# Attention body blocks of a two-layer decoder kernel: scores of the next pair ahead of the transposes of the last pair

## The chip, the core and the metric

The kernel runs on one core of one Trainium2 chip. The time is device microseconds (us) of one execution on that core; of several executions the median is given. The core has a matrix engine (TensorE; the profile calls its matmuls PE and its weight loads PEld), a vector engine (VectorE, DVE), an activation engine (ScalarE, ACT), GpSimd (POOL) and the queue that issues DMAs (SyncE, SP). Each engine runs its own list of instructions in order, and they meet only at semaphores: an instruction waits until a counter has reached a value, and others raise it when they end. TensorE writes to PSUM, which has eight banks of 512 fp32 numbers in each of 128 partitions.

## The reference

The whole network is an mLSTM layer, a gated ConvFFN, a shared K/V projection, a dilated attention layer, a second ConvFFN and a final norm, over 256 tokens of 1024 features. The change is in the attention layer, which is, cut to its core:

```python
def dilated_group(q, k, v, bias, win, dil):          # three groups: (128,1), (512,4), (2048,16)
    ...                                              # residue classes, current + previous block
    s = jnp.einsum('bnqrhe,bnkrhe->bnrhqk', qb, kc).astype(jnp.float32) * (dh ** -0.5) + bias
    s = jnp.where(valid, s, -jnp.inf)
    m = jnp.max(s, axis=-1, keepdims=True)
    p = jnp.exp(s - m)
    l = jnp.sum(p, axis=-1)
    o = jnp.einsum('bnrhqk,bnkrhe->bnrhqe', p.astype(vc.dtype), vc).astype(jnp.float32) / l[..., None]
    lse = m[..., 0] + jnp.log(l)
    ...

def dilated_attention_layer(x, k_sh, v_sh, norm_g, w_q, w_out, rel_bias):
    q = (rmsnorm(x, norm_g) @ w_q).reshape(Bsz, S, N_GROUPS, B_HEADS, B_HEAD_DIM)
    ...
    w = jax.nn.softmax(jnp.stack(lses), axis=0)      # the three groups of a head are merged
    out = jnp.sum(w[..., None] * jnp.stack(outs), axis=0)[:, :S]
    return out.astype(x.dtype).reshape(Bsz, S, B_HEADS * B_HEAD_DIM) @ w_out
```

k_sh and v_sh come from rmsnorm(x) @ w_kv. There are 16 heads of 64 features, in three groups.

## The kernel before

Every projection is computed in units of 256 output columns. A unit's fp32 weights are loaded to raw (SP), split by ACT into a rounded part whi (`hi`, L530) and by DVE or POOL into the rest wlo (`lo`, L925 or L483), and TensorE makes three matmuls for each of 8 slices of the 1024 input features. A unit has two output tiles of 128, called (j, 0) and (j, 1), so one tile is 24 matmuls of 256 columns into one PSUM bank.

The 16 heads are worked in four head blocks of four heads. The function `block` on each engine writes one: three times inside a loop (`last` False, the body blocks, which the change touches) and once behind it with an order of its own (`last` True, untouched). A body block has nine units, j = 0 to 8: q, k, q, k, v, v, v of this block and q, k of the next. Their results take turns in PSUM banks 0, 1 and 2. Before TensorE begins a tile it waits on ev_done until the tile three before it has been read out of its bank by DVE (`evac`, which is L1422 for q, L1427 for k and L1430 for v; for v ACT has first written the rounded part, L809).

The softmax work of the block runs between the tiles. It has eight steps s = 0 to 7, one for each head and half of the queries, taken in pairs. For step s:

- TensorE makes the scores (`scores(t)` makes the pair 2t, 2t+1; L1746; 64-row matmuls, one head in the upper and one in the lower half of the array) into bank 3 + s mod 3;
- DVE adds the bias and takes the maximum, writes SB (`biased`, L1306 and L1307) and negates the maximum (L1313);
- ACT takes the exponential in place with its sum (`soft`, L793), DVE inverts the sum (`inverse`, L1319), ACT scales (`normed`, L800);
- TensorE transposes the four 128x128 pieces of SB (`turned(s)`, L1757) into bank 6 or 7;
- ACT writes the rounded part PT (`p_hi`, L816) and DVE the rest (`p_lo`, L1325).

SB has two places and banks 6 and 7 are two, so `biased(s)` waits on tr_done for the transposes of s-2. `mixed(c)` (L1784 to L1792) multiplies the probabilities by V for two heads each.

The order is written out by hand on each engine. On TensorE `tile(4+t, 0)` stops after 12 of its 24 matmuls and calls `both_steps(t)` there; `tile(4+t, 1)` follows. After `tile(7, 1)` comes `mixed(0)`, then tile (8, 0) with the transposes of the last pair in its middle. DVE goes, for t = 1 to 3: p_lo(2t-2), biased(2t), biased(2t+1), inverse(2t), p_lo(2t-1), inverse(2t+1), evac(3+t, 1), half a `lo`, evac(4+t, 0). ACT goes: p_hi(2t-2), p_hi(2t-1), soft(2t), v_hi(3+t, 1), soft(2t+1), normed(2t), normed(2t+1), v_hi(4+t, 0), hi. One such stretch is called round t below.

Of the kernel before, what the change touches and what calls it, by code (L numbers as in the profile page):

```python
# [92 lines left out]
def build(nc, xT, vectors, b_if, a_w_in, a_w_out, w_kv, b_w_q, b_w_out, rel_bias, f_w_up,  # L93
          f_w_down, onehot, mask, group, out):
    ctx = ExitStack()
    with ctx:
# [238 lines left out]
        def score_out(s):  # L335

            return bank[3 + s % 3][:, :]
# [1122 lines left out]
        def _(pe):  # L1460
# [118 lines left out]
            for u in range(2, 12):  # L1579
                t = 2 * u  # L1580
# [139 lines left out]
            def block(i, step, last):  # L1720
# [4 lines left out]
                def tile(j, c, midway=None):  # L1725
                    tile_of(n0 + j, i, step, hb * 18 + (E_QKV + 2 * (2 + j)), 2 + j, c,
                            BODY[j][0], midway=midway)

                def scores(t):

                    hp, tt = divmod(t, 2)
                    if t == 0:

                        pe.wait_ge(ev_done, hb * 18 + (E_QKV + 12))
                    else:
                        pe.wait_ge(smax_done, hb * 8 + (2 * t - 1))
                    for g in range(NG):
                        for j in range(2):
                            rows = slice(j * DH, (j + 1) * DH)
                            ps = score_out(2 * t + j).rearrange("p (b k) -> p b k", b=4)  # L1740
                            keys = KT[rows, g, hp, :].rearrange("p (b k) -> p b k", b=NT)
                            if g == 0:
                                ps = ps[:, 0:2, :] if tt else ps[:, 0:4:3, :]
                            else:
                                ps, keys = ps[:, g + tt, :], keys[:, tt, :]
                            mm = t_.matmul(ps, QT[rows, g, hp, tt * P:(tt + 1) * P], keys,  # L1746
                                           start=True, stop=True)
                            if g == NG - 1:
                                mm.then_inc(sc_done, 1)

                def turned(s):

                    pe.wait_ge(p_done, hb * 8 + (s + 1))
                    if s >= 2:
                        pe.wait_ge(ptlo_done, hb * 8 + (s - 1))
                    for b, to in enumerate((0, 3, 1, 2) if head_of(s)[1] else (0, 1, 2, 3)):
                        mm = t_.transpose(turned_bank(s)[:, to * P:(to + 1) * P],  # L1757
                                          SB[:, s % 2, b * P:(b + 1) * P], ident[:])
                    mm.then_inc(tr_done, 1)

                def mixed(c, midway=None):


                    pe.wait_ge(ptlo_done, hb * 8 + (4 * c + 4))
                    if c == 0:

                        pe.wait_ge(ev_done, hb * 18 + (E_QKV + 18))

                    def weights(h, kt, g):

                        return Vs[:, kt, g, h, :, :].rearrange("p a e -> p (a e)")

                    def both(h):

                        return bank[PV_BANK[h]][:, :].rearrange("p (a q) -> p a q", a=2)

                    for h in (2 * c, 2 * c + 1):
                        if h == 1 and midway:
                            midway()
                        if c == 0:  # L1780
                            pe.wait_ge(smax_done, hb * 8 + (6 + h))
                        elif h == 3:
                            pe.wait_ge(alo_done, hb * HB + 1)
                        t_.matmul(both(h), weights(h, 0, 0),  # L1784
                                  PT[:, :, h, 0, :, :].rearrange("p a b q -> p a (b q)"),
                                  start=True, stop=False)
                        for g in range(1, NG):
                            for tt in range(NT):
                                t_.matmul(both(h)[:, :, tt * P:(tt + 1) * P], weights(h, tt, g),  # L1789
                                          PT[:, :, h, g, tt, :], start=False, stop=False)  # L1790
                        for part in range(2):
                            mm = t_.matmul(pv_out(h, slice(0, P)), weights(h, 1, 0),  # L1792
                                           PT[:, part, h, 3, :, :].rearrange("p b q -> p (b q)"),
                                           start=False, stop=part == 1)
                        mm.then_inc(pv_done, 1)
# [21 lines left out]
                if not last:  # L1817


                    def both_steps(t):  # L1820

                        if t:
                            turned(2 * t - 2)
                            turned(2 * t - 1)
                        if t < 4:
                            scores(t)

                    for t in range(4):
                        tile(4 + t, 0, lambda: both_steps(t))
                        if t < 3:  # L1830
                            tile(4 + t, 1)
                    tile(7, 1)
                    mixed(0)
                    tile(8, 0, lambda: both_steps(4))
                    tile(8, 1)
                    mixed(1)
                    return
# [77 lines left out]
```

## Time and profile before

| | |
|---|---|
| median of 3 runs | 757.89 us (757.81 to 758.04) |
| profiled execution | 757.89 us, of which the span of the trace is 756.1 us |
| granted TensorE clock over the span | 0.996 of full speed |
| PE busy | 747.4 us, 99% of the span |
| DVE / ACT / POOL busy | 534.8 / 456.0 / 225.3 us (71%, 60%, 30%) |
| the three body blocks | about 305 to 491 us, one every 62.0 us |

Busy time is the time in which an engine had at least one instruction under way. The profile draws each matmul with its latency, so neighbours overlap: a 256-column matmul is shown as 0.28 us and the next starts 0.11 to 0.12 us later. What counts for the time is the distance between starts. A line of the timeline with x8 or x12 merges so many instructions.

### The profile page before, as it was taken

What the parts mean: (1) busy time and instruction counts of PE and PEld (TensorE: products, weight loads), DVE (VectorE), ACT (ScalarE), POOL (GpSimd) and SP (SyncE); (2) the same over time, 40 slices, a digit from 0 to 9 for tenths busy, and PEclk for the clock granted to TensorE, in tenths of its full rate; (3) what the DMA queues carried; (4) which work ended last, traced back from release to release, by engine and by line L of the source; (5) the groups of instructions that cost most, each with busy time, mean ns of one, the idle gap of its engine ahead of it and who ended that gap; (6) DMA issues with size and microseconds to landing.
All of it is one profiled execution on the core that took longest, in us unless ns stands there. A gap on an engine that the chain in (4) does not pass through costs nothing.

```text
span 756.1 us, 16968 instructions
## 1 busy us (share of the span) xinstructions
PE 747.4 (99%) x6448; PEld 736.5 (97%) x6448; DVE 534.8 (71%) x1000; ACT 456.0 (60%) x602; POOL 225.3 (30%) x186
## 2 busy tenths in 40 slices
PE   9999999999999999999999999999999999999996
PEld 9999999999999999999999999999999999999996
DVE  6976877888888465466846746756788888888452
ACT  7754658566665556368457547736867566665452
POOL 2352256222233323330222222220214222233320
PEclk9999999999999999999999999999999999999998
DMA  9764365656554756953573394193455656554731
GB/s 283 232 196 146 112 223 167 210 181 218 170 176 145 234 183 200 295 170 116 172 230 123 128 277 151 55 293 123 158 165 170 210 180 218 170 179 143 235 111 55
DMA packets 140301, 136.24 MB, mean 180 GB/s; under 512 B 3825, under 2 KB 139201, under 8 KB 140260
## 3 DMA queue, kind: packets, MB, share of 16 engines
q1 hardware_dynamic: 129620, 130.43, 53.5%
q10 hardware_dynamic: 10640, 5.25, 2.7%
q8 instruction: 27, 0.44, 0.2%
q14 instruction: 14, 0.11, 0.1%
HBM read 134.54 MB, written 1.13 MB: 179 GB/s over the span
## 4 chain that ended last, share of the span: by engine, by line
PE 95%; DVE 2%; ACT 1%; issue 1%; POOL 0%; POOLq 0%; DVEq 0%
PE bank L1465 15%; PE bank L1466 15%; PE bank L1467 15%; PE banks L1467 9%; PE banks L1465 9%; PE banks L1466 9%; PE bank L1712 3%; PE bank L1714 3%; PE bank L1713 3%; PE banks L1746 2%; PE banks L1757 2%; PE bank L1499 1%; PE bank L1501 1%; PE bank L1500 1%; PE banks L1789 1%
## 5 line engine op out<-in xcount | busy, mean ns | idle before, releaser
L483 POOL TENSOR_TENSOR wlo<-raw,whi 128x512 fp32r<-128x512 f32 x162 | 212.0, 1341 | 481.1 <-ACT whi L530 481.1
L530 ACT ACTIVATE whi<-raw 128x2048 fp32r<-128x2048 f32 (+2 forms) x126 | 234.7, 1863 | 180.7 <-PE bank L1467 94.2
L925 DVE TENSOR_TENSOR wlo<-raw,whi 128x1024 fp32r<-128x1024 f32 x162 | 196.4, 1250 | 8.9 <-ACT whi L530 8.2
L1465 PE MATMUL bank<-xsA,whi 128*128 128x256 f32 x528 | 147.1, 279 | 0.0
L1467 PE MATMUL bank<-xsA,wlo 128*128 128x256 f32 x528 | 145.9, 276 | 0.0
L1466 PE MATMUL bank<-xsA,whi 128*128 128x256 f32 x528 | 145.8, 276 | 0.0
L1465 PE MATMUL bank<-xsB,whi 128*128 128x256 f32 x480 | 133.7, 279 | 0.3 <-DVE wlo L925 0.3
L1467 PE MATMUL bank<-xsB,wlo 128*128 128x256 f32 x480 | 132.6, 276 | 0.0
L1466 PE MATMUL bank<-xsB,whi 128*128 128x256 f32 x480 | 132.6, 276 | 0.0
L1465 PEld LDWEIGHTS bank<-xsA,whi 128*128 128x128 f32 x528 | 99.1, 188 | 0.6 <-DVE cb L1217 0.5
L1466 PEld LDWEIGHTS bank<-xsA,whi 128*128 128x128 f32 x528 | 99.1, 188 | 0.1
L1467 PEld LDWEIGHTS bank<-xsA,wlo 128*128 128x128 f32 x528 | 99.1, 188 | 0.0
L1465 PE MATMUL banks<-hs,whi 128*128 128x256 f32 x352 | 97.2, 276 | 0.0
L1466 PE MATMUL banks<-hs,whi 128*128 128x256 f32 x352 | 97.2, 276 | 0.0
L1467 PE MATMUL banks<-hs,wlo 128*128 128x256 f32 x352 | 97.2, 276 | 0.0
L1465 PEld LDWEIGHTS bank<-xsB,whi 128*128 128x128 f32 x480 | 90.1, 188 | 1.6 <-DVE cb L1217 0.5
L1466 PEld LDWEIGHTS bank<-xsB,whi 128*128 128x128 f32 x480 | 90.1, 188 | 0.0
L1467 PEld LDWEIGHTS bank<-xsB,wlo 128*128 128x128 f32 x480 | 90.1, 188 | 0.0
L1467 PEld LDWEIGHTS banks<-hs,wlo 128*128 128x128 f32 x352 | 66.1, 188 | 0.0
L1466 PEld LDWEIGHTS banks<-hs,whi 128*128 128x128 f32 x352 | 66.1, 188 | 0.0
L1465 PEld LDWEIGHTS banks<-hs,whi 128*128 128x128 f32 x352 | 66.1, 188 | 0.0
L1712 PE MATMUL bank<-whi,xsA 128*128 128x256 f32 x192 | 55.5, 289 | 0.0
(213 smaller groups left out, 1560.4 us busy)
## 6 DMA issues: line engine op xcount, KB each, us to landing
raw<-in_f_w_up SPq DMA_DIRECT2D x44, 1024.0 KB, 5.1
raw<-in_w_kv SPq DMA_DIRECT2D x24, 1024.0 KB, 6.1
raw<-in_f_w_down SPq DMA_DIRECT2D x16, 1024.0 KB, 5.1
raw<-in_b_w_q SPq DMA_DIRECT2D x12, 1024.0 KB, 5.1
raw<-in_a_w_in SPq DMA_DIRECT2D x10, 1024.0 KB, 5.8
raw<-in_f_w_down SPq DMA_DIRECT2D x8, 768.0 KB, 4.9
Bi<-bias_by_distance ACTq DMA_DIRECT2D x16, 320.0 KB, 7.5
raw<-in_a_w_out SPq DMA_DIRECT2D x4, 1024.0 KB, 5.4
```

The lines of the kernel that those rows point to most:

```text
L483: o = g.tensor_tensor(wlo[s][:, ka:kb, :], raw[s][:, ka * CW:kb * CW] .rearrange("p (k c) -> p k c", c=CW), whi[s][:, ka:kb, :].bitcast(F3 ...
L530: o = a.activation(whi[s][:, k0:k1, :], raw[s][:, k0 * CW:k1 * CW] .rearrange("p (k c) -> p k c", c=CW), ACT.Copy)
L925: v.tensor_tensor(wlo[s][:, ka:kb, :], raw[s][:, ka * CW:kb * CW].rearrange("p (k c) -> p k c", c=CW), whi[s][:, ka:kb, :].bitcast(F32), A ...
L1465: t_.matmul(ps, hi_w, hi_x, start=first, stop=False)
L1466: t_.matmul(ps, hi_w, lo_x, start=False, stop=False)
L1467: return t_.matmul(ps, lo_w, hi_x, start=False, stop=last)
L1499: t_.matmul(ps, xs[:, k, 0, cs], whi[s][:, kk, :], start=first, stop=False)
L1712: t_.matmul(ps, xs[:, k, 0, cs], whi[s][:, k, :], start=first, stop=False)
L1713: t_.matmul(ps, xs[:, k, 0, cs], wlo[s][:, k, :], start=False, stop=False)
L1714: mm = t_.matmul(ps, xs[:, k, 1, cs], whi[s][:, k, :], start=False, stop=last)
L1746: mm = t_.matmul(ps, QT[rows, g, hp, tt * P:(tt + 1) * P], keys, start=True, stop=True)
L1757: mm = t_.transpose(turned_bank(s)[:, to * P:(to + 1) * P], SB[:, s % 2, b * P:(b + 1) * P], ident[:])
```

## The change

In the middle of tile (4+t, 0) of a body block, `both_steps(t)` issued the transposes of pair 2t-2, 2t-1 and then the scores of pair 2t, 2t+1. Now it issues the scores first and the transposes behind them. For t = 0 there are no transposes and for t = 4 no scores, so the order differs at t = 1, 2, 3 of each of the three body blocks: nine places. No instruction and no wait is added or removed; the waits stand with the instructions they belong to.

```diff
                     def both_steps(t):
 
+                        if t < 4:
+                            scores(t)
                         if t:
                             turned(2 * t - 2)
                             turned(2 * t - 1)
-                        if t < 4:
-                            scores(t)
```

TensorE, body block, the middle of tile (4+1, 0), which is round 1. Banks 6 and 7 take the transposes, banks 3 to 5 the scores.

```order
 L1714 MATMUL bank<-whi_56,xsA 128x256
 L1707 REGISTER_ALU
-L1753 ISA [waits lo_done0]
+L1736 ISA [waits lo_done0]
+L1746 MATMUL banks<-KT,QT 128x256 [waits smax_done]
+L1746 MATMUL banks<-KT,QT 128x256
+L1746 MATMUL banks<-KT,QT 128x128 x4
 L1757 MATMUL banks<-ident,SB 128x128 [waits p_done]
 L1757 MATMUL banks<-ident,SB 128x128 x3
```

The six score matmuls stand ahead of the eight transposes. The same at rounds 2 and 3.

TensorE, the end of the same hunk: what stood behind the transposes and is gone from there.

```order
 L1757 MATMUL banks<-ident,SB 128x128 [waits p_done]
 L1757 MATMUL banks<-ident,SB 128x128 x3
-L1746 MATMUL banks<-KT,QT 128x256 [waits smax_done]
-L1746 MATMUL banks<-KT,QT 128x256
-L1746 MATMUL banks<-KT,QT 128x128 x4
 L1712 MATMUL bank<-whi_56,xsA 128x256
 L1713 MATMUL bank<-wlo_61,xsA 128x256
```

The tile's second half now follows the transposes instead of the scores.

DVE, body block, round 2, the same before and now: Vs is what evac of a v tile writes, PT what p_lo writes, SB what biased writes.

```order
L1325 TENSOR_TENSOR PT<-banks,PT 128x4x128 [waits pthi_done]
L1299 REGISTER_ALU
L1306 MEMSET carry 128x1 [waits tr_done,bi_in2,sc_done]
L1307 ISA SB,mxx<-banks,Bi 128x512
...
L1325 TENSOR_TENSOR PT<-banks,PT 128x4x128 [waits pthi_done]
L1319 RECIPROCAL linv<-lsum 128x1 [waits exp_done]
L1429 REGISTER_ALU [waits w_used0]
L1430 SCALAR_TENSOR_TENSOR Vs<-bank,rstd,Vs 128x4x64 [waits vhi_done]
```

Nothing moved on DVE, ACT, POOL or SP.

## Rows read from the trace of the kernel before

**Rows 1.** The page's first part: busy us, share of the span, instructions.

```profile
PE 747.4 (99%) x6448; PEld 736.5 (97%) x6448; DVE 534.8 (71%) x1000; ACT 456.0 (60%) x602; POOL 225.3 (30%) x186
```

**Rows 2.** Waits of PE: engine line waited for, us in total, times, longest.

```profile
PE banks L1533 <- POOL ones L459: 1.1, 1, 1.1
PE banks L1864 <- DVE acc L952: 0.8, 1, 0.8
PE banks L1875 <- DVE rstd L1451: 0.6, 1, 0.6
PE bank L1465 <- DVE wlo L925: 0.3, 1, 0.3
```

**Rows 3.** Timeline of PE, round 1: start us, duration us, line, operands, count.

```profile
335.30 0.28 PE L1714 MATMUL bank<-whi,xsA 128*128 128x256 f32 x1
335.42 1.04 PE L1757 MATMUL banks<-ident,SB 128*128 128x128 f32 x8
336.38 1.15 PE L1746 MATMUL banks<-KT,QT 64*128 64x256 f32 x12
337.46 0.39 PE L1712 MATMUL bank<-whi,xsA 128*128 128x256 f32 x1
```

**Rows 4.** Timeline of PE, round 0: scores right behind a tile's matmul.

```profile
328.37 0.28 PE L1714 MATMUL bank<-whi,xsA 128*128 128x256 f32 x1
328.58 1.15 PE L1746 MATMUL banks<-KT,QT 64*128 64x256 f32 x12
```

**Rows 5.** Timeline of PE, middle of tile (8, 0): transposes without scores.

```profile
360.53 1.04 PE L1757 MATMUL banks<-ident,SB 128*128 128x128 f32 x8
361.32 0.36 PE L1465 MATMUL bank<-xsA,whi 128*128 128x256 f32 x1
```

**Rows 6.** Timeline of ACT, round 1; in brackets idle time before and its releaser.

```profile
336.09 1.06 ACT L816 ACTIVATE PT<-banks 128x512 fp32r<-128x512 f32 x2
340.27 1.33 ACT L800 ACTIVATE SB<-SB,linv 128x512 f32<-128x512 f32 x2
342.07 1.91 ACT L530 ACTIVATE whi<-raw 128x2048 fp32r<-128x2048 f32 x1
```

**Rows 7.** Timeline of DVE, round 1.

```profile
336.70 0.69 DVE L1325 TENSOR_TENSOR PT<-banks,PT 128x512 fp32r<-128x512 f32 x1 [0.81 <-ACT PT L816]
337.57 0.69 DVE L1307 CUSTOM_DVE_ANT_0 SB<-banks,Bi 128x512 f32<-128x512 f32 x1 [0.18 <-issue]
...
340.51 0.48 DVE L1430 SCALAR_TENSOR_TENSOR Vs<-bank,rstd,Vs 128x256 fp32r<-128x256 f32 x1
```

**Rows 8.** Timeline, last head block: transposes whose p_hi was waiting for them.

```profile
543.43 0.66 PE L1757 MATMUL banks<-ident,SB 128*128 128x128 f32 x4
...
544.12 0.60 ACT L816 ACTIVATE PT<-banks 128x512 fp32r<-128x512 f32 x1 [0.35 <-PE banks L1757]
```

**Rows 9.** Timeline of DVE, last head block: biased behind p_lo, its scores long made.

```profile
524.60 0.69 DVE L1325 TENSOR_TENSOR PT<-banks,PT 128x512 fp32r<-128x512 f32 x1 [0.53 <-ACT PT L816]
525.21 0.69 DVE L1307 CUSTOM_DVE_ANT_0 SB<-banks,Bi 128x512 f32<-128x512 f32 x1
```

**Rows 10.** Timeline of PE: first matmuls of (6,0), (7,0), mixed(0); first transposes of rounds 2, 3.

```profile
341.81 0.28 PE L1712 MATMUL bank<-whi,xsA 128*128 128x256 f32 x1
...
343.22 0.27 PE L1757 MATMUL banks<-ident,SB 128*128 128x128 f32 x1
...
349.61 0.28 PE L1465 MATMUL bank<-xsB,whi 128*128 128x256 f32 x1
...
351.03 0.27 PE L1757 MATMUL banks<-ident,SB 128*128 128x128 f32 x1
...
357.31 0.39 PE L1784 MATMUL banks<-PT,Vs 128*128 128x512 f32 x1
```

**Rows 11.** Timeline of DVE: evac(5, 1) in round 2 and evac(6, 1) in round 3.

```profile
348.30 0.48 DVE L1430 SCALAR_TENSOR_TENSOR Vs<-bank,rstd,Vs 128x256 fp32r<-128x256 f32 x1
...
356.11 0.48 DVE L1430 SCALAR_TENSOR_TENSOR Vs<-bank,rstd,Vs 128x256 fp32r<-128x256 f32 x1
```

**Rows 12.** Timeline of DVE and PE in the second FFN: a tile's start that waited.

```profile
596.00 0.48 DVE L1217 SCALAR_TENSOR_TENSOR cb<-bank,vcols,cb 128x254 f32<-128x254 f32 x1
...
596.54 0.39 PE L1465 MATMUL bank<-xsB,whi 128*128 128x256 f32 x1
596.76 0.28 PE L1466 MATMUL bank<-xsB,whi 128*128 128x256 f32 x1
```

## Prediction

> **What bounds the kernel now.** I read the busy times first, then the waits of PE, then the timelines of PE, ACT and DVE through one body block. The busy row shows PE under way for 99% of the span [rows 1]. The waits row by row say more: PE waited for another engine four times in all, none of them in an attention block [rows 2]. So in the body blocks the time is the sum of the distances between PE's starts. Two things can move it: a change in those distances, or a wait that PE does not have today. The second needs the slack of what PE waits for, which no wait row shows, so it has to be read as the distance between a releaser's end and the start it releases.
>
> **The distances on PE.** Call T the start of the last tile matmul before the middle; in round 1 T is 335.30. Today the transposes start at T+0.12, the scores 0.96 later and the tile goes on 1.08 after that [rows 3]. Alone, eight transposes take 0.79 until the tile's next start, so going over to the scores costs them 0.17 more [rows 3, 5]. Scores right behind a tile matmul start 0.21 behind it, 0.09 later than transposes do [rows 3, 4]. The trace has no place where transposes follow scores. The nearest rows bound what that costs beyond the 1.08: nothing below, and above 0.11, which is what a first matmul pays whose weights could not be loaded ahead (its successor starts 0.22 behind it instead of 0.11 to 0.12) [rows 12]. Per place the new order is therefore 0.09 dearer at the entry, 0.17 cheaper in the middle and 0 to 0.11 dearer behind the scores: -0.08 to +0.03, times nine places -0.7 to +0.3 us. By itself this is nothing.
>
> A rule of the Trainium skill bears on it (TensorEngine Tiling (Array Packing), Key Properties): changing the tiling mode, from full height to 64-row tiles and back, drains TensorE. Both orders have two such changes per place, so by the rule alone this term would be 0; by the rows it is the -0.7 to +0.3 us above. The 0.09 and 0.17 agree with a drain of that order.
>
> **What the move delays.** The transposes of pair 2t-2, 2t-1 come later, and a chain hangs on them: p_hi(2t-2) on ACT, p_lo(2t-2) on DVE, and behind it in DVE's own order biased(2t), biased(2t+1) and at the end evac(3+t, 1). The early scores cannot help that chain, since on DVE p_lo(2t-2) stands ahead of biased(2t). Worked out for round 1:
>
> - Scores start at T+0.21 = 335.51 [rows 4]; the transposes 1.08 later, at 336.59 [rows 3].
> - p_hi starts 0.69 after the first transpose when ACT waits for it and the transposes' weights were not loaded ahead [rows 8]: 337.28. Before: 336.09 [rows 6]. It is 1.19 later.
> - p_lo starts 0.61 after p_hi [rows 6, 7]: 337.89.
> - biased(2) starts 0.61 after p_lo where its scores are long there [rows 9]: 338.50. Today it is 0.87 after p_lo [rows 7]; I put that difference, 0.26, down to the scores, which end just then and from now on are early. So biased(2) is 0.93 late, not 1.19.
> - From there to evac(4, 1) each step waits for the one before (biased, soft on ACT, inverse, evac), so all is late by 0.93: it starts at 340.51 + 0.93 = 341.44 and ends at 341.92 [rows 7].
>
> Who waits for evac(4, 1)? Tile (6, 0), which takes the same bank. It starts today at 341.81 [rows 10], 0.82 after evac's end (340.51+0.48 = 340.99). That slack is smaller than the 0.93. A tile start that waited comes 0.06 after its releaser's end (596.48 to 596.54) and its second matmul is 0.11 late [rows 12]. So tile (6, 0) is effectively at 341.92+0.06+0.11 = 342.09: 0.28 later than today. The few hundredths gained or lost in the middle do not count, since the wait swallows them.
>
> Rounds 2 and 3 repeat this against their own middle. evac(5, 1) starts 5.08 after the first transpose of today (343.22 to 348.30), evac(6, 1) also 5.08 (351.03 to 356.11) [rows 10, 11], round 1 5.09. Add the shift of 0.93 and 0.48+0.06+0.11 = 0.65:
>
> - round 2: 343.22+5.08+0.93+0.65 = 349.88 against 349.61 of tile (7, 0): 0.27;
> - round 3: 351.03+5.08+0.93+0.65 = 357.69 against 357.31 of mixed(0), whose first matmul waits on ev_done until evac(6, 1) has written the last of V: 0.38 [rows 10].
>
> Each round starts anew because a PE that waited also starts its next middle later, and the chain hangs on that middle. The shift does not pile up: ACT's hi, at 342.07+0.93 = 343.00, ends at 344.91 [rows 6], and round 2's p_hi can start only at 343.22-0.12+0.28+0.21+1.08+0.69 = 345.36. The transposes themselves wait for nothing new: normed(2), normed(3) end at 340.27+1.33 = 341.60 today [rows 6], 342.5 then, and round 2's transposes start at 344.7 then.
>
> **The sum.** 0.28+0.27+0.38 = 0.93 us per body block, three blocks: 2.8 us. The profiled execution took 757.89 us, the same as the median of the runs, so no correction: 757.89+2.8 = 760.7 us. After mixed(0) I expect no further wait: what DVE and ACT do next hangs on PE's products and the last transposes, which moved with PE. The last head block and all DMAs keep their order; SP's loads are released by lo, at most 0.9 us later.
>
> **The bounds.** The loss is a small difference of large numbers, nine times over, so each 0.1 us in the shift is 0.9 us in the time. Upper end: the 0.26 that I credit to early scores is only issue time (the row calls it issue), so the shift is 1.19 and the loss 2.8+9x0.26 = 5.1 us: 763.0. Lower end: transposes behind scores pay nothing for their weights (shift 0.06 to 0.1 less) and a restarted tile pays no 0.11: 2.8-9x0.2 = 1.0 us: 758.9.
>
> **The rivals.**
> - The slack holds. PE does not wait in its tiles, because the shift is under about 0.7 us (the slack of 0.82 less the 0.06 of the release and the 0.11 of the weights). For it: the trace shows no wait of PE here at all, and 0.93 is not far from 0.7. Against: the transposes cannot start before six score matmuls have run, and that alone is 1.17 (0.21+1.08-0.12), of which the early scores give back at most 0.26. The time is then the PE term alone, 757.2 to 758.2, middle 757.7. The point where it decides is the end of evac(4, 1) against the start of tile (6, 0).
> - The new order is faster outright. Early scores let PE fill a wait for p_done with scores. For it: that would be so wherever the transposes wait. Against: normed ends at 341.60 and the transposes start at 343.22 [rows 6, 10], so there is no such wait; the most it could be is the -0.7 us above: 757.2, not a measurable gain.
> - The full shift arrives (1.19, the upper end above): 763.0. For it: the row names issue, not PE. Against: where the scores were early the gap is absent [rows 9]. Or a second wait appears behind the first, at mixed(0) or tile (8, 0), and adds some tenths per block: 762 to 764.
>
> **How the numbers follow.** Forecast, small waits at the three places of each block: 0.62, with 759.0 to 762.2 as its own range. Full shift or a second wait: 0.15. The slack holds: 0.19. Faster outright: 0.04. 0.2% is 1.5 us, about what a measurement of this kernel can tell from no change. Slower by over 1.5 us takes nearly all of the first (0.57) and the second case: 0.72; within 0.2% takes the rest of the first and nearly all of the slack case: 0.24; faster 0.04. The range that leaves out two in ten runs from 757.9 to 763.2.
>
> **What would show it.** In the changed profile PE should have a wait row for L1712, L1465 and L1784 on DVE's L1430 (Vs), nine times, 0.2 to 0.4 us each. p_hi should start 0.63 to 0.74 us behind the first transposes and have ACT idle before it; biased should follow p_lo after 0.61; the block should repeat every 62.9 us instead of 62.0. The forecast is wrong if PE has no such waits (shift under 0.7), or if biased still trails p_lo by 0.87 (then 763).

## The result and the profile after

The changed kernel takes 761.14 us (median of 6 runs, 760.74 to 761.93) against 757.96 us of the kernel before (6 runs beside it, 757.81 to 758.13). The ratio is 1.0039, 95% interval 1.0029 to 1.0049: slower, by some 3 us. The forecast was 760.7 us. The profiled execution took 761.42 us with a span of 759.7 us.

The page's busy row answers to [rows 1]:

```profile
PE 749.5 (99%) x6448; PEld 736.9 (97%) x6448; DVE 533.7 (70%) x1000; ACT 455.9 (60%) x602; POOL 225.5 (30%) x186
```

Nothing there tells why. The waits of PE's weight loads do. Columns: engine, line, waited for, us in total, times, longest.

```profile
PEld banks L1784 <- DVE Vs L1430: 1.3, 3, 0.4
...
PEld bank L1712 <- DVE Vs L1430: 0.9, 3, 0.3
PEld bank L1465 <- DVE Vs L1430: 0.8, 3, 0.3
```

Nine waits for the read-out of a v tile, three per body block, 3.0 us together. The trace of before has none. They stand under PEld: in this trace the first weights of a tile that may not start yet are not loaded either, and the matmul before it is still drawn with its latency, so that PE looks busy. Among PE's own waits only the longest ones show:

```profile
PE banks L1784 <- DVE Vs L1430: 0.7, 3, 0.2
```

Now round 1 of the first body block, PE first. It answers to [rows 3]; the places are read against the last tile matmul (335.75 here, 335.30 there).

```profile
335.75 0.28 PE L1714 MATMUL bank<-whi,xsA 128*128 128x256 f32 x1
335.96 1.15 PE L1746 MATMUL banks<-KT,QT 64*128 64x256 f32 x12
337.04 1.09 PE L1757 MATMUL banks<-ident,SB 128*128 128x128 f32 x8
337.88 0.37 PE L1712 MATMUL bank<-whi,xsA 128*128 128x256 f32 x1
```

Scores start after 0.21, transposes 1.08 later, the tile 0.84 after them, that is 0.05 more than the 0.79 of [rows 5]. The whole insertion takes 2.13 us, where it took 2.16. The kernel before has one more row under PEld that this one lacks:

```profile
PEld banks L1746 <- issue: 1.5, 9, 0.2
```

These are the nine places where scores followed transposes, 0.17 each: the middle term of the prediction, which the new order saves.

ACT and DVE in the same round answer to [rows 6, 7]:

```profile
337.73 1.09 ACT L816 ACTIVATE PT<-banks 128x512 fp32r<-128x512 f32 x2 [1.10 <-PE banks L1757]
...
339.89 0.72 ACT L793 ACTIVATE SB<-SB,nmx 128x512 f32<-128x512 f32 x1 [1.07 <-DVE nmx L1313]
```

```profile
338.36 0.69 DVE L1325 TENSOR_TENSOR PT<-banks,PT 128x512 fp32r<-128x512 f32 x1 [2.02 <-ACT PT L816]
338.97 0.69 DVE L1307 CUSTOM_DVE_ANT_0 SB<-banks,Bi 128x512 f32<-128x512 f32 x1
...
341.91 0.48 DVE L1430 SCALAR_TENSOR_TENSOR Vs<-bank,rstd,Vs 128x256 fp32r<-128x256 f32 x1
```

T is again the start of the last tile matmul. p_hi starts 1.98 after T (0.79 before), with ACT idle before it, waiting for the transposes; p_lo 0.63 later; biased 0.61 after p_lo with no gap; evac 6.16 after T (5.21 before). And PE's tile (6, 0), which waits for that evac, then tile (7, 0) and mixed(0) [rows 10]:

```profile
342.45 0.19 PEld L1712 LDWEIGHTS bank<-whi,xsA 128*128 128x128 f32 x1 [0.28 <-DVE Vs L1430]
350.55 0.19 PEld L1465 LDWEIGHTS bank<-xsB,whi 128*128 128x128 f32 x1 [0.28 <-DVE Vs L1430]
358.63 0.19 PEld L1784 LDWEIGHTS banks<-PT,Vs 128*128 128x128 f32 x1 [0.42 <-DVE Vs L1430]
```

evac ends at 341.91+0.48 = 342.39 and the tile's weights, and with them its first matmul, start 0.06 later, at 342.45.

For what follows I use one more measure. The three body blocks are all that differs between these kernels, so I read the start of the first scores of the first body block and of the last head block:

```profile
328.58 1.15 PE L1746 MATMUL banks<-KT,QT 64*128 64x256 f32 x12
...
514.64 1.15 PE L1746 MATMUL banks<-KT,QT 64*128 64x256 f32 x12
```

That is the kernel before, and this is the changed one:

```profile
329.03 1.15 PE L1746 MATMUL banks<-KT,QT 64*128 64x256 f32 x12
...
518.09 1.15 PE L1746 MATMUL banks<-KT,QT 64*128 64x256 f32 x12
```

The stretch is 186.06 us before and 189.06 us after: 3.00 us, or 1.00 per block. Another 0.45 us of the profiled execution lies ahead of 329.03, in a part of the program which the change does not touch.

### The profile page after: what moved, and what is told of

Same layout as the page of the kernel before. It is cut to its first block, busy times and chain, and to the rows that moved or that the text cites. A ratio compares the mean times of both kernels' runs of the same rounds, so it can differ in the third digit from the quotient of the medians.

```text
span 759.7 us, 16968 instructions
## 1 busy us (share of the span) xinstructions
PE 749.5 (99%) x6448; PEld 736.9 (97%) x6448; DVE 533.7 (70%) x1000; ACT 455.9 (60%) x602; POOL 225.5 (30%) x186
## 4 chain that ended last, share of the span: by engine, by line
PE 88%; DVE 4%; ACT 3%; issue 3%; DMA 1%; POOLq 0%; POOL 0%; DVEq 0%
PE bank L1465 15%; PE bank L1467 14%; PE bank L1466 14%; PE banks L1465 9%; PE banks L1467 9%; PE banks L1466 9%; PE banks L1746 2%; PE bank L1712 2%; PE bank L1714 2%; PE bank L1713 2%; PE banks L1757 2%; ACT SB L793 1%; PE bank L1499 1%; PE bank L1501 1%; PE bank L1500 1%
## 5 line engine op out<-in xcount | busy, mean ns | idle before, releaser
L925 DVE TENSOR_TENSOR wlo<-raw,whi 128x1024 fp32r<-128x1024 f32 x162 | 196.4, 1249 | 9.0 <-ACT whi L530 8.4
```

The costliest lines, as they stand in the source:

```text
L925: v.tensor_tensor(wlo[s][:, ka:kb, :], raw[s][:, ka * CW:kb * CW].rearrange("p (k c) -> p k c", c=CW), whi[s][:, ka:kb, :].bitcast(F32), A ...
```

## The experiments

The theory is the late read-out: late transposes delay p_hi, p_lo, biased and so evac(3+t, 1), which frees a bank that PE wants (in round 3 it completes the V that mixed(0) reads). The main rival is that the new order is dearer on PE itself. The others are that the delay piles up, and that another wait stands close behind. The change was measured in a set of its own; the next four kernels ran beside each other, then three, then the last two. "Before" is the kernel before in the same set. Each stretch is read from one profiled execution.

| kernel | time, us | before, us | ratio (95%) | stretch, us | against 186.06 |
|---|---|---|---|---|---|
| the change | 761.14 | 757.96 | 1.0039 (1.0029 to 1.0049) | 189.06 | +3.00 |
| early_evac_new | 757.91 | 758.50 | 0.9996 (0.9987 to 1.0005) | 185.50 | -0.56 |
| early_evac_old | 758.69 | 758.50 | 1.0001 (0.9992 to 1.0011) | 186.07 | +0.01 |
| new_k5 | 764.36 | 758.50 | 1.0078 (1.0064 to 1.0092) | 192.20 | +6.14 |
| new_k3 | 758.26 | 758.50 | 0.9998 (0.9989 to 1.0007) | 185.99 | -0.07 |
| old_k7 | 762.10 | 758.24 | 1.0047 (1.0034 to 1.0061) | 189.83 | +3.77 |
| scores_between | 757.72 | 758.24 | 0.9996 (0.9987 to 1.0005) | 185.56 | -0.50 |
| round3_only | 759.27 | 758.24 | 1.0014 (1.0005 to 1.0023) | 187.29 | +1.23 |
| early_new_k7 | 758.06 | 758.53 | 0.9993 (0.9983 to 1.0002) | 185.87 | -0.19 |
| early_old_k7 | 758.34 | 758.53 | 1.0001 (0.9991 to 1.0010) | 186.06 | 0.00 |

**Taking the read-out off the chain.** On ACT and DVE the read-out of tile (3+t, 1) goes ahead of p_hi and p_lo; its tile has been complete since before the middle.

```diff
 # ACT
                         if t:
+                            v_hi(3 + t, 1)
                             p_hi(2 * t - 2)
                             p_hi(2 * t - 1)
                         soft(2 * t)
-                        if t:
-                            v_hi(3 + t, 1)
                         soft(2 * t + 1)
 # DVE
                         if t:
+                            evac(3 + t, 1)
                             p_lo(2 * t - 2)
 ...
                         inverse(2 * t + 1)
-                        if t:
-                            evac(3 + t, 1)
```

> Scores first as in the changed kernel, and the read-out of tile (3+t, 1) (v_hi on ACT, evac on DVE) moved ahead of p_hi(2t-2) and p_lo(2t-2), so that it no longer hangs on the transposes. Late read-out theory: the nine waits of PE on L1430 are gone, the block repeats every 61.9 us and the time is 757.4 to 757.9 us. Rival, the new order is dearer on PE itself: nothing of the 3.2 us comes back, 761.1 us. Rival, the next wait in line (exp and products) takes over: 758.5 to 760.

Three lines of its DVE in round 1:

```profile
336.47 0.48 DVE L1430 SCALAR_TENSOR_TENSOR Vs<-bank,rstd,Vs 128x256 fp32r<-128x256 f32 x1 [0.69 <-ACT Vs L809]
...
337.81 0.69 DVE L1325 TENSOR_TENSOR PT<-banks,PT 128x512 fp32r<-128x512 f32 x1 [0.85 <-ACT PT L816]
338.42 0.69 DVE L1307 CUSTOM_DVE_ANT_0 SB<-banks,Bi 128x512 f32<-128x512 f32 x1
```

p_lo and biased are as late as in the changed kernel (biased 0.61 behind p_lo again), but evac ends at 336.95 and no wait of PE on L1430 is left. All 3 us come back. The stretch is even 0.56 us shorter than before, 0.06 per place: that is what the new order is worth on PE when nothing waits. So the rival is wrong in sign, by a few hundredths. No second wait takes over.

The control:

> The kernel before with the same early read-out. Control for the first run. Late read-out theory: there was no wait to remove, so 757.7 to 758.2 us. If the early read-out is a gain of its own, it is well under 757.5 us and the first run has to be compared with this one.

The early read-out alone moves nothing: 0.01 us in the stretch. What came back in the first run was a wait and no gain of its own.

**The same chain later and earlier.** The changed kernel with its middle at another feature slice; 4 is the slice of the change, 5 and 3 are the runs. Shown is the call for slice 5; the lines that hand the number on to the tile are left out here and in the next diff.

```diff
-                        tile(4 + t, 0, lambda: both_steps(t))
+                        tile(4 + t, 0, lambda: both_steps(t), 5 if t else KD // 2)
```

> Changed kernel with the middle of tiles (5..7, 0) one feature slice later (after 15 matmuls, not 12), so transposes and read-out come 0.35 us later against the next tile. Late read-out theory: every wait grows by 0.35 us, nine of them, 761.1 + 3.1 = 764.2 us, block period 64.1 us. Rival, cost of the order on PE: the place in the tile does not matter, 761.1 us.

> Changed kernel with the middle one slice earlier (after 9 matmuls). Late read-out theory: the read-out has 0.35 us more, the waits of rounds 1 and 2 (0.19 us of start, 0.11 us of weights) vanish, that of round 3 at mixed(0) nearly: 757.5 to 758.2 us. Rival, cost of the order on PE: 761.1 us.

The waits of the run at slice 5:

```profile
PEld banks L1784 <- DVE Vs L1430: 2.3, 3, 0.8
PEld bank L1712 <- DVE Vs L1430: 1.9, 3, 0.6
PEld bank L1465 <- DVE Vs L1430: 1.9, 3, 0.6
```

Nine waits again, each 0.34 us longer on average ((6.1-3.0)/9). The stretch grows by 3.14 us over the change, where 9x0.35 = 3.15 was expected: past the slack the added lateness is paid in full. At slice 3 the two waits at tiles are gone and a rest stands at mixed(0). Its DVE and PEld there:

```profile
356.72 0.49 DVE L1430 SCALAR_TENSOR_TENSOR Vs<-bank,rstd,Vs 128x256 fp32r<-128x256 f32 x1
```

```profile
356.99 0.19 PEld L1467 LDWEIGHTS bank<-xsB,wlo 128*128 128x128 f32 x1
357.26 0.19 PEld L1784 LDWEIGHTS banks<-PT,Vs 128*128 128x128 f32 x1
```

evac ends at 357.21 and the weights start 0.05 later, 0.16 behind where an unhindered load would be (0.11 apart). That is 0.16 per block, and 3x0.16 is the distance between this run's -0.07 and the -0.56 without waits. No wait row shows it.

**The old order, late.** Transposes first as before, but the middle at slice 7.

```diff
-                        tile(4 + t, 0, lambda: both_steps(t))
+                        tile(4 + t, 0, lambda: both_steps(t), 7 if t else KD // 2)
```

> The kernel before, transposes first, but the middle of tiles (5..7, 0) after 21 of 24 matmuls, 1.05 us later. Late read-out theory: it is the lateness that costs and not the order; read-out 1.05 us late against slacks of 0.82, 0.83 and 0.72 us gives 0.40 + 0.39 + 0.50 us per block, 3.9 us in all: 761.8 us, with nine waits of PE on L1430. Rival, the order costs: 758.0 us.

```profile
PEld banks L1784 <- DVE Vs L1430: 1.2, 3, 0.4
...
PEld bank L1712 <- DVE Vs L1430: 1.0, 3, 0.3
PEld bank L1465 <- DVE Vs L1430: 1.0, 3, 0.3
```

The old order shows the same nine waits and costs 3.77 us of stretch, 3.9 expected. The order as such is not the cause, lateness is. Its DVE also bears on the 0.26, the part of the delay that the prediction took off for early scores:

```profile
337.67 0.69 DVE L1325 TENSOR_TENSOR PT<-banks,PT 128x512 fp32r<-128x512 f32 x1 [1.86 <-ACT PT L816]
338.56 0.69 DVE L1307 CUSTOM_DVE_ANT_0 SB<-banks,Bi 128x512 f32<-128x512 f32 x1 [0.19 <-issue]
```

Here biased trails p_lo by 0.89 (0.87 in [rows 7]); with the scores ahead it is 0.61 or 0.62 in every run. What the trace calls issue is the end of the scores. Wherever the gap is longer than 0.62, biased starts 0.03 to 0.04 after the scores are drawn to end, and the gap follows them: in early_old_k7 (last pair of runs below) the scores end later against p_lo in round 1 than in round 3, and the gap is 0.89, 0.83 and 0.77. In early_evac_old the scores are behind the transposes too, but the early read-out makes p_lo start at 337.08, late enough for the scores, and the gap is 0.62.

**One step's transposes on each side.** turned(2t-2), scores(t), turned(2t-1); the diff is against the changed kernel.

```diff
+                        if t:
+                            turned(2 * t - 2)
                         if t < 4:
                             scores(t)
                         if t:
-                            turned(2 * t - 2)
                             turned(2 * t - 1)
```

> Middle in the order transposes of 2t-2, scores, transposes of 2t-1. Late read-out theory: p_hi(2t-2) and p_lo(2t-2) are as early as before, biased(2t) even a little earlier, no wait of PE, and one more change between full height and 64 rows than neither order has does not arise: 757.7 to 758.6 us. Rival, any score ahead of any transpose costs: between 759 and 761 us. If p_hi(2t-1), now late, holds up soft(2t) on ACT: waits of under 0.1 us, 758.5 us.

```profile
335.40 0.60 PE L1757 MATMUL banks<-ident,SB 128*128 128x128 f32 x4
335.93 1.15 PE L1746 MATMUL banks<-KT,QT 64*128 64x256 f32 x12
337.00 0.66 PE L1757 MATMUL banks<-ident,SB 128*128 128x128 f32 x4
337.42 0.36 PE L1712 MATMUL bank<-whi,xsA 128*128 128x256 f32 x1
```

```profile
336.67 0.69 DVE L1325 TENSOR_TENSOR PT<-banks,PT 128x512 fp32r<-128x512 f32 x1 [0.81 <-ACT PT L816]
337.29 0.69 DVE L1307 CUSTOM_DVE_ANT_0 SB<-banks,Bi 128x512 f32<-128x512 f32 x1
...
340.23 0.49 DVE L1430 SCALAR_TENSOR_TENSOR Vs<-bank,rstd,Vs 128x256 fp32r<-128x256 f32 x1
```

Scores still stand ahead of half the transposes, yet evac is 0.26 us earlier than before against T (340.23 - 335.28, T from this trace's last tile matmul, is 4.95 against 5.21), and PE has no wait on it. The only transposes that must not be late are those of step 2t-2. Those of 2t-1 are late here, and p_hi(2t-1) starts at 337.70, but soft(2t) still follows biased(2t) after 0.91 us (0.92 before), so it is not held up. The stretch is 0.50 us shorter than before; as a whole run that is 0.9996, which these runs cannot tell from no change.

**One round only.** The new order in round 3 alone; the diff is against the changed kernel.

```diff
-                        if t < 4:
+                        if t == 3:
                             scores(t)
                         if t:
                             turned(2 * t - 2)
                             turned(2 * t - 1)
+                        if t < 3:
+                            scores(t)
```

> Scores first only in round 3 of each body block, rounds 1 and 2 as before. Late read-out theory with rounds that stand alone: one wait per block, at mixed(0), 0.30 us of start and 0.10 us of weights, 1.2 us in all: 759.1 us, and no wait at tiles (6, 0) and (7, 0). Rival, the delay piles up from round to round: mixed(0) waits less here than in the changed kernel, under 758.5 us.

```profile
PEld banks L1784 <- DVE Vs L1430: 1.3, 3, 0.4
```

mixed(0) waits as long as in the changed kernel, the two tiles not at all, and the stretch is 1.23 us longer than before. The rounds stand alone; nothing piles up.

**What is late next.** With the read-out off the chain the middle was moved to slice 7 in both orders.

> Scores first, early read-out of tile (3+t, 1), and the middle after 21 of 24 matmuls: the transposes come 2.1 us later against the next tile than in the kernel before. Late read-out theory: the read-out was the only thing behind the transposes that PE wanted soon, so no wait on L1430 and a time as with the early read-out alone, 757.4 to 758.2 us. Rival, a second wait close behind (the copies and sums before mixed(1), or lo of the next block's first unit, 1 to 2 us of slack each): some tenths at mixed(1) or at the next block's first tile, 758.5 to 761 us.

> Transposes first, early read-out, middle after 21 matmuls. The same chain as in the run with the late middle alone, but without the read-out on it: late read-out theory 757.8 to 758.4 us, the 3.8 us of that run gone. Rival, the late transposes cost through something else: about 762 us as there.

Neither has a wait on L1430. The old order returns to the stretch of before to the hundredth, 3.77 us less than the same late middle with the read-out on the chain. The new order stays at -0.19; it is 0.37 us longer than with the middle at slice 4, with no wait row for it. The two traces place it. From the first mark to mixed(0) both take 28.54 us. The difference of the first block begins at the next block's first tile, behind mixed(1). First early_evac_new, then early_new_k7:

```profile
364.07 1.82 DVE L925 TENSOR_TENSOR wlo<-raw,whi 128x1024 fp32r<-128x1024 f32 x1
366.71 0.30 PEld L1792 LDWEIGHTS banks<-PT,Vs 128*128 128x128 f32 x2
366.94 0.19 PEld L1465 LDWEIGHTS bank<-xsB,whi 128*128 128x128 f32 x1
```

```profile
365.32 1.83 DVE L925 TENSOR_TENSOR wlo<-raw,whi 128x1024 fp32r<-128x1024 f32 x1
366.94 0.30 PEld L1792 LDWEIGHTS banks<-PT,Vs 128*128 128x128 f32 x2
367.28 0.19 PEld L1465 LDWEIGHTS bank<-xsB,whi 128*128 128x128 f32 x1
```

That tile waits for the first half of its `lo` (L925). In early_evac_new the half ends at 365.89, 1.05 ahead of the tile's weights. In early_new_k7 it ends at 367.15, and the weights come 0.34 behind those of L1792 instead of 0.23. So the rival named before the run, the `lo` of the next block's first unit, is most likely here, though worth only 0.37 us in all; no run moves that `lo` alone. With the read-out off the chain, transposes 1.05 us later cost nothing (early_old_k7), and transposes 2.2 us later, at 337.77 here, have just reached the next wait.

## Why the prediction was right

- **No wait of PE before, so only starts and new waits count.** Right: the body blocks repeat every 62.02 us before and 63.02 us after, and the difference is waits.
- **Distances on PE, -0.7 to +0.3 us.** Measured without waits: -0.56 us in nine places, 0.06 each. The unknown was what transposes pay behind scores: 0.05 us, in the middle of its bounds. The starts give 0.09-0.17+0.05 = -0.03 per place. Another -0.02 is in no term of the prediction: the tile's second matmul comes 0.20 behind its first, where it came 0.22.
- **Shift of p_hi, 1.19.** Measured 1.98-0.79 = 1.19.
- **Shift of biased, 0.93, thanks to the early scores.** Measured 3.22-2.27 = 0.95 (338.97-335.75 against 337.57-335.30), and evac's also 0.95. The credit of 0.26 was real, as the late old order shows; without it the prediction's own sum gives 763.0 us.
- **The waits: 0.28, 0.27, 0.38 per block.** Middle to middle the rounds are 8.11 and 8.07 us long (329.03's block: scores at 335.96, 344.07, 352.14) against 7.80 and 7.81 before [rows 3, 10], so 0.31 and 0.26; from the last middle to mixed(0) 0.30 later and 0.11 for its weights, 0.41. Sum 0.98 against 0.93; the stretch has 1.00.
- **No pile-up, nothing late behind mixed(0).** Right, by the run with one round and by the change's wait rows, where nothing new stands behind mixed(0). With the middle at slice 7 the next wait is just reached.
- **Small misses:** I looked for the waits in PE's rows. Six of the nine stand only under PEld. For the same reason "none of them in an attention block" is too strong for the kernel before: under PEld its last head block has short waits, such as 0.2 us of L1784 on DVE's L1325. Its body blocks have none on another engine, and the argument needs only that.

The rival that the slack would hold was close: 0.35 us less lateness, one feature slice, and the loss is gone (new_k3). The loss is the part of 0.95 us that stands over the slack, nine times; with the waits just given the slack is 0.64, 0.69 and 0.54 us in rounds 1, 2 and 3.

## What to carry to other kernels

When the bound engine runs two inserted jobs back to back, trace the chain that each starts on the other engines to the buffer it frees at its end, and compare its delay with the slack there. The loss came from a bank read-out that had nothing to do with the jobs and only stood behind them in DVE's list. Either half of a fix was enough here: the first step's transposes ahead of the scores (scores_between), or the read-out off the chain (early_evac_new). A read-out whose input is long complete belongs ahead of work that waits for the bound engine. Slack between a releaser's end and the start it releases appears in no wait row; compute it from the timeline before anything is made later.

## What was not expected

The stretch between two marks deep in the program agrees to 0.01 us in three kernels with the old order and no wait (186.06, 186.07, 186.06 us, one execution each), while whole runs of the kernel before scatter from 757.8 to 759.3 us. In the traces compared, part of that lies ahead of the first mark (328.48 to 329.03 us) and part behind the second: 241.5 us are left there to the end of the span in the kernel before and 242.2 in early_evac_old, whose granted clock over the span is 0.995 instead of 0.996. For an effect of tenths the stretch in the trace tells more than the times.
